# Moving VectorE work inside the two scans of a gated linear-attention layer, and reordering the projection behind them

## What was changed

- Batch 0: the first half's weight subtraction is made in four quarters, one behind each growth of levels 2 and 3; the second and third halves are made behind the last level, next to the read-out of batch 0.
- Batch 1: the eight head-norm products are made two at a time at levels 2 and 3; the turning of the normed outputs of batch 0 and its remainders move behind level 7.
- GpSimd waits for all query growths of batch 0 before it makes the diagonal keys and first queries of batch 1.
- The output projection goes token tile by token tile; the turns of batch 1 alternate with it. `pair` goes tile by tile as well (in all its uses), and each tile waits for its own norm only.
- The up weights of the first unit of layer 1 are loaded into the arena instead of the ring, so they can land once the last read-out is done, and their highs and lows are made during the output projection.

```diff
@@ -533,13 +533,18 @@
+        def up_raw(l, j, s):
+
+            return region(2048, UNIT) if (l, j) == (1, 0) else ring[:, s, :]
+
         def plan_ffn(l, T):
...
             for j in range(FC // 2):
-                stream(("up", l, j), (lambda s: ring_col(s, 0, 256), colblock(w, j * 256, 256)),
-                       (lambda s: ring_col(s, 256, 256), colblock(w, FF + j * 256, 256)))
+                stream(("up", l, j), *[(lambda s, l=l, j=j, g=g: up_raw(l, j, s).rearrange("p (k n) -> p k n", k=KC)
+                                        [:, :, 256 * g:256 * g + 256], colblock(w, FF * g + j * 256, 256))
+                                       for g in range(2)])
                 for i in range(2):
@@ -578,15 +583,17 @@
                     add(("st", b, n - 2), "act")
-                elif n < 6 and b:
-                    add(("turn", "o1", n - 4, 0), "dve")
+            if b:
+                for t in XS:
+                    add(("turn", "o1", t, 0), "dve")
             for t in XS:
...
             col_unit(("wo1", b), a["hgrn_w_out"][0], b * 512)
-            for t in XS:
+        for t in XS:
+            for b in range(2):
                 add(("wo1", b, t), "dve")
@@ -684,7 +691,7 @@
             s = [x for x in order if (x < RING - 1 or not narrow) and x not in held][0]
-            s = {("wo0", 0): 0, ("wo0", 1): RING - 1}.get(key, s)
+            s = {("wo0", 0): 0, ("wo0", 1): RING - 1, ("up", 1, 0): RING - 1}.get(key, s)
             order.remove(s)
@@ -891,7 +898,7 @@
             s = slot_of[unit_no[("up", l, fc // 2)]]
-            raw = ring[:, s, :].rearrange("p (k g i c) -> p k g i c", k=KC, g=2, i=2)[:, :, g, fc % 2, :]
+            raw = up_raw(l, fc // 2, s).rearrange("p (k g i c) -> p k g i c", k=KC, g=2, i=2)[:, :, g, fc % 2, :]
             w = w_split[fc % 2]
@@ -944,6 +951,7 @@
             pool.wait_ge(psum_ready, group[unit_end[HG_UNITS[-1]]] + 1)
+            pool.wait_ge(q_grown, 2 * (NL + 1))
             diagonal_keys(1)
@@ -1078,16 +1086,17 @@
-                await_next(xn_ready, 2)
-                for q in range(4):
-                    key = ("pair", tag, v, q)
-                    ps = bank(key)
-                    for c in range(2):
-                        k = 2 * q + c
-                        for t in range(2 * v, 2 * v + 2):
+                for t in range(2 * v, 2 * v + 2):
+                    await_next(xn_ready)
+                    for q in range(4):
+                        key = ("pair", tag, v, q)
+                        ps = bank(key) if t % 2 == 0 else PS[group[key] % BANKS]
+                        for c in range(2):
+                            k = 2 * q + c
                             m = mm(ps[:, c * SEQ + t % 2 * P:c * SEQ + t % 2 * P + P], xr[:, t, k * P:(k + 1) * P],
                                    diag[:, t, :], True, True)
-                    close(m, key)
+                        if t % 2:
+                            close(m, key)
@@ -1393,9 +1402,10 @@
                         context_state(b, n - 2)
-                    elif n < 6 and b:
+                if b:
+                    for t in XS:
                         await_next(o_ready)
-                        turn_o1(0, n - 4)
+                        turn_o1(0, t)
                 await_next(q_grown, 2)
@@ -1424,15 +1434,15 @@
             pe.wait_ge(o1_low_ready, 2)
-            for b in range(2):
-                for t in XS:
-                    wo1_chunks(b, t, range(KC // 2))
+            for t in XS:
+                wo1_chunks(0, t, range(KC // 2))
             for t in XS:
...
                 turn_o1(1, t)
-            pe.wait_ge(o1_low_ready, 4)
-            for b in range(2):
-                for t in XS:
+                wo1_chunks(1, t, range(KC // 2))
+            for t in XS:
+                pe.wait_ge(o1_low_ready, 3 + t)
+                for b in range(2):
                     close(wo1_chunks(b, t, range(KC // 2, KC)), ("wo1", b, t))
@@ -1787,10 +1797,10 @@
-            def square_sum(t):
+            def square_sum(t, squares=xn[:, 1, :]):
                 await_next(res_ready)
-                do(act.activation(xn[:, 1, :], xr[:, t, :], ACT.Square, accum_out=stat[:, t:t + 1]))
+                do(act.activation(squares, xr[:, t, :], ACT.Square, accum_out=stat[:, t:t + 1]))
                 do(act.activation(stat[:, t:t + 1], stat[:, t:t + 1], ACT.Sqrt, bias=C("eps6")[:, 0:1], scale=1.0 / D),
@@ -1823,11 +1833,12 @@
                     weights_high(l, 0)
-                square_sum(0)
-                square_sum(1)
                 if l:
...
                     weights_high(l, 1)
+                for t in XS:
+                    square_sum(t, region(0, D) if l else xn[:, 1, :])
+                if l:
                     await_next(coef_ready)
@@ -1842,8 +1853,8 @@
                 else:
-                    pe_past(("wo1", 0, XT - 1))
-                raw = ring[:, s, :].rearrange("p (k g i c) -> p k g i c", k=KC, g=2, i=2)
+                    pe_past(("turn", "o1", XT - 1, 1))
+                raw = up_raw(l, fc // 2, s).rearrange("p (k g i c) -> p k g i c", k=KC, g=2, i=2)
                 for g in range(2):
@@ -2135,6 +2146,9 @@
                     pe_past(("lev", 1, NL, 0))
+                elif j:
+                    act.wait_ge(q_grown, 2 * (NL + 1))
+                    act.wait_ge(k_grown, 2 * NL)
                 do(act.activation(wo1_half(b, z), ring_col(s, 256 * z, 256), ACT.Copy), wo1_high_ready)
@@ -2159,15 +2173,15 @@
                         take_state(b, n - 2)
-                    elif n < 6 and b:
-                        take_turned_o1(0, n - 4)
-                    if b == 0 and n == 3:
+                    if b == 0 and n == 1:
                         wo1_part(0)
-                    if b and n == 1:
-                        wo1_part(1)
-                    if b and n == 2:
-                        wo1_part(2)
-            wo1_part(3)
+                if b:
+                    for t in XS:
+                        take_turned_o1(0, t)
+                    wo1_part(3)
+                else:
+                    wo1_part(1)
+                    wo1_part(2)
             for t in XS:
@@ -2496,13 +2510,14 @@
                 coefs(1, 1)
-                for b in range(2):
-                    for t in XS:
-                        add_tile("wo1", b, t, GATE[(1, 0)])
-                inverse_norm(0)
-                inverse_norm(1)
                 weights_low(1, 0)
                 weights_low(1, 1)
+                for t in XS:
+                    add_tile("wo1", 0, t, GATE[(1, 0)])
+                    if t:
+                        inverse_norm(0)
+                    add_tile("wo1", 1, t, GATE[(1, 0)])
+                inverse_norm(1)
                 split_pair(("f", 1), 0, 1, 1, hT_high, hT_low, x_high, x_low)
@@ -2806,18 +2821,20 @@
-            def normed(b):
+            def head_scales(b):
...
                 do(dve.reciprocal(v, v))
-                for t in XS:
-                    v = take(("ro", b, t)) if b else ro[:, t, :]
-                    s = F if b else dve_step
-                    for i in range(4):
-                        cut, at = slice((4 * b + i) * P, (4 * b + i + 1) * P), t * 8 + 4 * b + i
-                        do(STT(out=ro[:, t, cut], in0=v[:, i * P:(i + 1) * P], scalar=stat[:, at:at + 1],
-                               in1=rg[:, t, cut], op0=ALU.mult, op1=ALU.mult), s if i == 3 else dve_step)
+
+            def normed(b, t, heads):
+
+                v = take(("ro", b, t)) if b else ro[:, t, :]
+                for i in heads:
+                    cut, at = slice((4 * b + i) * P, (4 * b + i + 1) * P), t * 8 + 4 * b + i
+                    do(STT(out=ro[:, t, cut], in0=v[:, i * P:(i + 1) * P], scalar=stat[:, at:at + 1],
+                           in1=rg[:, t, cut], op0=ALU.mult, op1=ALU.mult), F if b and i == 3 else dve_step)
+                if heads[-1] == 3:
                     signal(o_ready)
@@ -2828,12 +2845,19 @@
-            def wo1_rest(j):
+            def wo1_rest(j, quarters=range(4)):
                 b, z = WO1_HALVES[j]
                 s = slot_of[unit_no["wo1", b]]
-                await_next(wo1_high_ready)
-                do(TT(hw_low[:, s, :, 256 * z:256 * z + 256], ring_col(s, 256 * z, 256),
-                      wo1_half(b, z).bitcast(F32), ALU.subtract), wo1_low_ready)
+                if quarters[0] == 0:
+                    await_next(wo1_high_ready)
+                if len(quarters) == 4:
+                    do(TT(hw_low[:, s, :, 256 * z:256 * z + 256], ring_col(s, 256 * z, 256),
+                          wo1_half(b, z).bitcast(F32), ALU.subtract), wo1_low_ready)
+                    return
+                for q in quarters:
+                    k = slice(2 * q, 2 * q + 2)
+                    do(TT(hw_low[:, s, k, 256 * z:256 * z + 256], ring_col(s, 256 * z, 256)[:, k, :],
```

(29 more changed lines are left out.)

## The program it belongs to

```python
for layer in range(DEPTH):
    ...
    yx, yc = hgrn2_bidir(hx, hc, hgrn_w_in[j], hgrn_w_out[j], hgrn_o_gain[j], lb_sched[layer], not last)
    x = x + g1 * yx                                  # output projection, gated
    hx2 = rms_norm(x, norm2_g[layer]) * (1.0 + sc2) + sh2
    x = x + g2 * conv_glu(hx2, ffn_w_up[layer], ffn_conv_w[layer], ffn_conv_b[layer], ffn_w_down[layer])
```

## The kernel as it stood

| what | us |
|---|---|
| median of 3 runs (2480.47 to 2489.22) | 2485.72 |
| the profiled execution, its own time | 2479.97 |
| its span | 2478.1 |
| TensorE busy / VectorE busy / ScalarE busy / GpSimd busy | 2311.1 / 935.6 / 761.8 / 79.2 |
| mean granted clock of TensorE | 0.979 |
| second batch's levels, on the chain from first level to read-out | 987.03 to 1028.52 |
| VectorE, last two query growths of batch 0, GpSimd busy beside them | 2.49 and 2.71 |
| VectorE, such a growth in the second batch, most often | 0.69 to 1.6 |
| the same engine's two weight subtractions within batch 1 (L2835) | 2.29 each |
| first output-projection matmul after the turned outputs, wait of TensorE before it | 2.08 |
| last matmul of the output projection ends | 1062.59 |
| VectorE, four subtractions for the up weights (L896), from 1066.85 | 5.00 |
| granted clock of TensorE, 980 to 983, and 1.00 from there to 995 | 1.00 |
| load of the first up weights issued | 1057.16 |

### Its profile

How to read it: one execution, slowest core, us unless ns; L and a number is a source line. 1 busy time by engine, 2 the same in 40 slices (tenths; PEclk the granted TensorE clock), 3 DMA queues, 4 the chain that set the end, 5 groups by cost and what they waited for, 6 DMA issues and landing times.

```text
span 2478.1 us, 32289 instructions
## 1 busy us (share of the span) xinstructions
PE 2311.1 (93%) x13342; PEld 1523.5 (61%) x13342; DVE 935.6 (38%) x1545; ACT 761.8 (31%) x1137; POOL 79.2 (3%) x68
## 2 busy tenths in 40 slices
PE   5989889999999998899999889999999999999997
PEld 4944677786787898789889786333333333333332
DVE  5466453444242546666554766111111111111112
ACT  4367442333143422255444762111111111111101
POOL 0000000000000224200000000000000000000000
PEclk9999999999999997999999999999999999999999
DMA  9287045322221330055455155999999999999996
GB/s 341 69 294 222 29 143 180 108 97 102 85 102 68 104 119 17 1 170 193 182 196 195 52 141 232 427 428 428 428 429 429 428 428 429 428 428 429 429 428 296
DMA packets 142483, 603.14 MB, mean 243 GB/s; under 512 B 6720, under 2 KB 52032, under 8 KB 117664
## 3 DMA queue, kind: packets, MB, share of 16 engines
q1 hardware_dynamic: 142368, 601.52, 61.9%
HBM read 600.44 MB, written 1.05 MB: 243 GB/s over the span
## 4 chain that ended last, share of the span: by engine, by line
PE 71%; DMA 16%; ACT 6%; DVE 5%; issue 1%; SPq 0%; ACTq 0%; DVEq 0%
PE bank L1042 70%; DMA arena<-in_w_up 8%; DMA ring<-in_w_up 6%; DMA ring<-in_ada_w 1%; ACT arena L2007 1%; ACT w_high L2201 1%; ACT modp L1782 1%; ACT arena L2361 0%; DVE arena L2791 0%; ACT wide_p L2258 0%; ACT w_split L1848 0%; PE bank L1267 0%; PE bank L1684 0%; ACT arena L2270 0%; DVE hw_low L2740 0%
## 5 line engine op out<-in xcount | busy, mean ns | idle before, releaser
L1042 PE MATMUL bank<-arena 128*64 128x512 f32 (+7 forms) x2256 | 444.1, 512 | 46.7 <-ACTq L781 29.2
L1042 PE MATMUL bank<-hT_high,w_split 128*128 128x512 f32 (+1 forms) x1408 | 348.1, 338 | 2.4 <-DVE hT_low L2432 2.2
L1042 PEld LDWEIGHTS bank<-arena 128*64 128x64 f32 (+2 forms) x2256 | 175.2, 157 | 276.2 <-issue 193.4
L1042 PE MATMUL bank<-ring,arena 128*64 128x512 f32 (+1 forms) x1248 | 301.6, 598 | 22.2 <-ACT arena L2361 11.8
L1042 PEld LDWEIGHTS bank<-hT_high,w_split 128*128 128x128 f32 x1408 | 243.2, 191 | 31.5 <-issue 3.6
L1042 PE MATMUL bank<-hT_low,w_split 128*128 128x512 f32 (+1 forms) x704 | 237.1, 337 | 0.0
L1042 PEld LDWEIGHTS bank<-ring,arena 128*64 128x64 f32 (+1 forms) x1248 | 100.4, 141 | 208.4 <-issue 181.6
L3094 DVE TENSOR_SCALAR arena<-bank 128x512 f32<-128x512 f32 x32 | 22.1, 692 | 543.9 <-PE bank L1042 543.6
L1042 PE MATMUL bank<-freed_w,arena 128*64 128x512 f32 x768 | 170.8, 595 | 6.2 <-ACT arena L2361 5.5
L1042 PEld LDWEIGHTS bank<-hT_low,w_split 128*128 128x128 f32 x704 | 134.4, 191 | 14.3 <-issue 1.0
L1042 PEld LDWEIGHTS bank<-freed_w,arena 128*64 128x64 f32 x768 | 53.2, 137 | 116.7 <-issue 102.5
(11 more groups left out here) (408 smaller groups left out, 3961.4 us busy)
## 6 DMA issues: line engine op xcount, KB each, us to landing
ring<-in_ada_w SPq DMA_DIRECT2D x24, 2048.0 KB, 8.3
ring<-in_w_gate SPq DMA_DIRECT2D x24, 2048.0 KB, 27.8
arena<-in_w_up SPq DMA_DIRECT2D x24, 2048.0 KB, 29.9
ring<-in_w_down SPq DMA_DIRECT2D x24, 2048.0 KB, 29.5
arena<-in_w_down SPq DMA_DIRECT2D x24, 2048.0 KB, 31.3
ring<-in_w_up SPq DMA_DIRECT2D x24, 2048.0 KB, 27.2
arena<-in_w_gate SPq DMA_DIRECT2D x24, 2048.0 KB, 27.7
ring<-in_ffn_w_up SPq DMA_DIRECT2D x44, 1024.0 KB, 7.7
```

Source lines behind the costliest of these rows:

```text
L1042: return pe.matmul(o, l, r, start=start, stop=stop)
```

## On the chip

Change in run time: -1.6%.

The changed kernel takes 2445.82 us (median of 4 runs, 2444.30 to 2449.41) against 2485.64 us before (4 runs): a ratio of 0.9843, 95% interval 0.9823 to 0.9864, 39.8 us less. The profiled execution of the changed kernel is its slowest one (2449.41 us, span 2447.3) and that of the kernel before is a fast one (2479.97 us), so the two spans differ by 30.8 us alone. A second profile of the changed kernel, taken with the experiments, has a span of 2443.4.

A forecast was written before the change was run, and what follows sets the result against it. TensorE was taken to set the pace wherever VectorE does not make it wait, each wait costing twice through the clock. Gains of 13, 7 and 8 us sum to 28, taken as 25: 2461 us, 8 in 10 within 2450 to 2473.

The forecast's parts named there:

- the mechanism in the scans: Layer 1's two scans: TensorE's waits for VectorE cost twice, as the granted clock falls to 0.50 behind them.
- the 2.30 us piece: First scan: one weight subtraction before the 3.05 us wait; in quarters it should no longer stop TensorE, 2 to 3 us.
- The first scan and its read-out: Heads 0–3 of layer 1: less idle, full clock behind it, shorter wait before the read-out and its half-clock part; about 13 us.
- the last two growths: Before the first read-out: two growths took 2.49 and 2.71 us beside GpSimd, which now starts later; 3 us.
- The second scan: Heads 4–7 of layer 1: the 4.75 us wait goes, and some 5 us at the low clock; some 7 us.
- The tail: Output projection and entry into the second feed-forward: waits covered or filled, VectorE's weight subtractions leave the path; 8 us.
- VectorE would still set the pace of the levels whose products it moves: Second scan: VectorE still sets the pace of the masked levels; of 41.5 us some 7 go.
- the sum of 28 us: Layer 1's scans, read-outs, output projection and feed-forward entry: all gains together 28 us, of which 25 were taken.
- small new gaps will stay: In the changed stretch of layer 1: the reason given for taking 25 us instead of 28.
- moves along whole: Expert stage: fed by DMA, its loads start when the dense part frees buffers, so it shifts as a whole; no separate gain.
- The way to slower: Both scans: short pieces put VectorE behind, TensorE at low clock, some 30 us longer than forecast, 2491 us; chance of slower 0.03.

The follow-up runs named there:

- the scans' part alone: The kernel before with divided pieces, moved halves, GpSimd's wait and norm products by token tile; projection order, up weights and ring slots as before: 2460.75 us, ratio 0.9904.

## Looking back

### Why the prediction was right about the scans and wrong in its number

It forecast 2461 us (2450 to 2473); 2445.8 was measured. The direction held, and the mechanism in the scans; the gain of 25 us should have been 40, and 8 us of it came from a mechanism that the forecast had ruled out.

**The main cause of the gain, as forecast: in the scans TensorE no longer waits for VectorE long enough to lose its clock.** From the scans' first query growth to the first feed-forward matmul the time fell from 145.8 to 114.8 us, in both profiles of the changed kernel: 31.0 of the 39.8 us, 23.0 in the scans and the read-out between them and 8.0 behind them. Waits of 3.05, 3.43 and 4.75 us became 0.95 us or less, and the granted clock, 0.50 for some 27 us behind the first of them, stays at 1.00 through both scans. With one weight subtraction put back in one piece of 2.30 us and its high part put back to level 3, in a kernel otherwise as changed, TensorE waited 3.05 us once, ran 15 or 16 matmuls in 3 us instead of 29, and the kernel took 13.0 us more (11.4 of it in this stretch), although VectorE had 0.9 us less to do. The Trainium skill, page "TensorE: Matmul & The Clock Gate", section "What's actually happening", says that the clock has a low and a full state, set by how busy the engine was of late; the rows with 0.50 and 1.00 agree.

**What the forecast misread in this step is where the 3.05 us came from.** It named the 2.30 us piece alone, while the row that it used shows VectorE idle for 2.11 us just before it, for the high part that ScalarE makes. The change also made that high part earlier. That alone would have left about 0.9 us of the wait (an estimate, 3.05 - 2.11); how much the division into quarters added is open.

**The first scan and its read-out, forecast at 13 us: 15.1.** The scan fell by 10.8 and the way to the second by 4.3. The forecast had named GpSimd as what made the last two growths 2.49 and 2.71 us long. That held: with its wait taken out of the changed kernel they took 2.72 and 2.71 us, with it 0.69, and the stretch grew by 4.5 us.

**The second scan, forecast at 7: 7.9. The tail, forecast at 8: 8.0** by the trace, and 6.8 by the run that had the scans' part alone (121.6 against 114.8 us). What was done in the second scan was not taken back by itself. There the forecast had said that VectorE would still set the pace of the levels whose products it moves; it hardly did, as TensorE was idle for 0.1 us in the first scan's levels up to the last and for 1.4 us in the whole second scan.

**The first step that failed was the deduction:** the sum of 28 us was cut to 25 "as small new gaps will stay". Gaps did stay in the scans (0.95, 0.63, 0.51 us), but none brought the low clock, and the terms together came to 31.0. Of the 6 us that the forecast fell short here, 3 are this deduction, which had no row behind it, and 3 the size of the terms, the first scan's above all.

**The second step that failed was that the expert stage "moves along whole".** It shrank from 931.4 to 923.5 us. The forecast held that its loads start when the dense part frees buffers, but did not ask which buffer. By counting the first up weights to the third ring slot, the change exchanged slots 0 and 1 for everything behind; the first expert's first half no longer had to wait for the last projection's weights to be used, and its load was issued 0.4 us behind the router's instead of 30. Exchanging the slots alone, with all else as before, gave 9.0 us (2476.67 against 2485.65); exchanging them back in the changed kernel cost 8.4 us (2454.18). It took both steps to leave the range: with the slots exchanged back the 2454.18 us lie inside it, and 8 to 9 us off the forecast 2461 would lie inside it as well. 31.0 us in the changed stretch, 0.5 in the feed-forward and 8 or so for the experts make up the 39.8 measured.

**The way to slower did not come about.** The forecast gave it 2491 us, with TensorE at the low clock in both scans; the many short pieces never kept TensorE waiting for 1 us, and it kept the full clock in both.

### What to carry to other kernels

Where a helper engine's work stands between two matmuls, look at the longest single wait that it gives TensorE and not at its sum: here 3.2 us in four pieces, with their input made early, beat 2.30 in one piece with the input made late by 11.4 us. Before dividing such a piece, look at what it waits for itself: 2.11 us of that wait were another engine's. Where buffers rotate, write down the owner of every slot before and after a change, down to the last consumer: moving one load changed which wait stood before a DMA-bound stage 400 us later. And for a work item that is moved out of the way of VectorE, look at what GpSimd runs beside it in its new place: each slowed the other here.

### What the runs showed of the hardware

- VectorE's products took 0.69 us alone and 2.72 us beside a GpSimd product of 2.80 us. It goes both ways: in the changed kernel, beside the two moved subtractions, GpSimd's two products took 8.78 us instead of 5.54, and the two subtractions 6.83 instead of 4.6. Both stand next to the read-out; TensorE waited 0.27 us for GpSimd there.
- Unaltered code in the front of block two took 279.7 to 285.3 us in eight profiles, with TensorE busy 4.8 us longer at a lower mean clock in one execution of the changed kernel than in another. The length goes with the time at a granted clock of 0.50: about 14 us of it where the front took 280 us, and 27 where it took 285.3. The Trainium skill, page "TensorE: Matmul & The Clock Gate", section "What's actually happening", says that how many matmuls run at the low clock differs between runs of one kernel, by where the gate stands when the kernel starts; no run here tests this cause. That the 6.5 us which the kernel without GpSimd's wait lost outside its altered stretch come from there is likely from its profile (5.5 us more than the second profile of the changed kernel) but was not tested by itself.
- The DMA stream of the experts ran at 428 GB/s from the first expert to the last in the kernel before. A head start of 5.3 MB, 12 us of stream, brought 8 to 9 us, as with it the stream fell to 271 GB/s (423 without) for 10 us early in the first experts.
